# First k step of a modulation made by one engine, and a 1024-column normalisation cut in two

**Profiler page.** How to read it: one execution, slowest core, us unless ns; L and a number is a source line. 1 busy time by engine, 2 the same in 40 slices (tenths; PEclk the granted TensorE clock), 3 DMA queues, 4 the chain that set the end, 5 groups by cost and what they waited for, 6 DMA issues and landing times.

```text
span 835.1 us, 12491 instructions
## 1 busy us (share of the span) xinstructions
PE 804.4 (96%) x4692; PEld 712.5 (85%) x4692; DVE 690.8 (83%) x585; ACT 540.1 (65%) x564; POOL 30.4 (4%) x48
## 2 busy tenths in 40 slices
PE   4999999999999999999999999999999999999994
PEld 4999788999999888898877888888888888888883
DVE  4998786788889875879378898988989888988997
ACT  5347836534343333766477887869788787978774
POOL 1000000000000000000001000000000000000121
PEclk9999999999999999999999999999999999999998
DMA  9999685599899996399938999999999999999991
GB/s 338 412 420 369 230 318 186 190 364 363 320 371 382 375 347 262 126 352 421 423 130 319 402 343 421 345 412 352 405 401 369 409 338 425 352 414 379 376 383 50
DMA packets 46649, 283.79 MB, mean 340 GB/s; under 512 B 6012, under 2 KB 6015, under 8 KB 19988
## 3 DMA queue, kind: packets, MB, share of 16 engines
q1 hardware_dynamic: 41002, 269.06, 83.2%
q0 software_dynamic: 3440, 12.08, 3.6%
q10 hardware_dynamic: 2170, 2.13, 0.9%
HBM read 258.09 MB, written 25.17 MB: 339 GB/s over the span
## 4 chain that ended last, share of the span: by engine, by line
PE 84%; DVE 7%; ACT 4%; issue 2%; DMA 2%; SPq 0%; DVEq 0%; ACTq 0%
PE ps L2136 10%; PE ps L2137 10%; PE ps L2141 10%; PE ps L1682 7%; PE ps L1685 7%; PE ps L1684 7%; PE ps L2153 5%; PE ps L2154 5%; PE ps L2159 5%; PE ps L1649 4%; PE ps L1647 4%; PE ps L1648 4%; DMA ring<-in_ada_w 2%; DVE w_lo L1022 2%; PE ps L2168 1%
## 5 line engine op out<-in xcount | busy, mean ns | idle before, releaser
L1481 DVE TENSOR_TENSOR w_lo<-ring,w_hi 128x2048 fp32r<-128x2048 f32 (+1 forms) x96 | 209.7, 2201 | 34.4 <-ACT w_hi L897 33.5
L559 ACT ACTIVATE w_hi<-ring 128x2048 fp32r<-128x2048 f32 (+1 forms) x58 | 110.2, 1900 | 151.8 <-PE ps L1685 93.7
L897 ACT ACTIVATE w_hi<-ring 128x2048 fp32r<-128x2048 f32 (+1 forms) x96 | 175.9, 1841 | 20.8 <-PE ps L2141 13.5
L1022 DVE TENSOR_TENSOR w_lo<-ring,w_hi 128x2048 fp32r<-128x2048 f32 (+1 forms) x58 | 131.7, 2271 | 45.9 <-ACT w_hi L559 45.7
L1682 PE MATMUL ps<-hT_hi,w_hi 128*128 128x256 f32 x512 | 146.0, 285 | 1.8 <-DVE hT_lo L1095 1.5
L1684 PE MATMUL ps<-hT_lo,w_hi 128*128 128x256 f32 x512 | 144.9, 283 | 0.0
L1685 PE MATMUL ps<-hT_hi,w_lo 128*128 128x256 f32 x512 | 144.9, 283 | 0.0
L1682 PEld LDWEIGHTS ps<-hT_hi,w_hi 128*128 128x128 f32 x512 | 98.2, 192 | 3.1 <-issue 2.2
L2136 PE MATMUL ps<-w_hi,xe_hi 128*128 128x512 f32 (+1 forms) x256 | 98.3, 384 | 1.9 <-DVE xe_lo L1562 1.9
L1684 PEld LDWEIGHTS ps<-hT_lo,w_hi 128*128 128x128 f32 x512 | 98.2, 192 | 0.2 <-issue 0.2
L1685 PEld LDWEIGHTS ps<-hT_hi,w_lo 128*128 128x128 f32 x512 | 98.2, 192 | 0.0
(11 more groups left out here) (345 smaller groups left out, 1404.6 us busy)
## 6 DMA issues: line engine op xcount, KB each, us to landing
ring<-in_moe_w_gu SPq DMA_DIRECT2D x64, 1024.0 KB, 6.5
ring<-in_ada_w SPq DMA_DIRECT2D x48, 1024.0 KB, 6.9
ring<-in_moe_w_down SPq DMA_DIRECT2D x40, 1024.0 KB, 7.9
ring<-in_moe_w_gu SPq DMA_DIRECT2D x32, 768.0 KB, 8.6
ring<-in_ffn_w_gu SPq DMA_DIRECT2D x22, 1024.0 KB, 5.9
ring<-in_sb_w_in SPq DMA_DIRECT2D x12, 1024.0 KB, 9.7
ring<-in_ffn_w_down SPq DMA_DIRECT2D x11, 1024.0 KB, 7.3
x_rows<-blank SPq DMA_DIRECT2D x1, 8704.0 KB, 27.9
```

The costliest lines, as they stand in the source:

```text
L559: act.activation(w_hi[m % 2][:, 0:cols_n], ring[n % R][:, 0:cols_n], ACT.Copy).then_inc(hi_done, 1)
L897: act.activation(m_hi[k % NB][:, 0:n_c], ring[(N0 + k) % R][:, 0:n_c], ACT.Copy).then_inc(hi_done, 1)
L1022: dve.tensor_tensor(w_lo[m % 2][:, 0:cols_n], ring[n % R][:, 0:cols_n], w_hi[m % 2][:, 0:cols_n].bitcast(F32), ALU.subtract).then_inc(free ...
L1481: dve.tensor_tensor(m_lo[k % NB][:, 0:n_c], ring[(N0 + k) % R][:, 0:n_c], m_hi[k % NB][:, 0:n_c].bitcast(F32), ALU.subtract).then_inc(free ...
```

**Old kernel.**

| | us |
|---|---|
| median of 3 runs | 836.61 (836.43 to 838.68) |
| the profiled execution | 836.63 |
| its span | 835.1 |
| TensorE busy in it | 804.4 (96%) |
| VectorE busy | 690.8 (83%) |
| ScalarE busy | 540.1 (65%) |
| GpSimd busy | 30.4 (4%) |

**Reference program.**

```python
mod = (cond @ ada_w[layer] + ada_b[layer])[:, None, :]
sh_m, sc_m, g_m, sh_f, sc_f, g_f = jnp.split(mod, 6, axis=-1)
h = _rmsnorm(x, gn[0]) * (1.0 + sc_m) + sh_m
...
x = x + g_m * _rmsnorm(y, gn[1])
h = _rmsnorm(x, gn[2]) * (1.0 + sc_f) + sh_f
...
x = x + g_f * _rmsnorm(y, gn[3])
```

**Change tried.** In each of the three modulations VectorE itself makes `hT_hi` of k = 0 by a copy, subtracts for `hT_lo` of k = 0 straight after, and modulates k = 1 only then. ScalarE's part of the first half loses `upper(0, 1)`. In `normalise`, the second 128 rows are multiplied as two instructions of 512 columns with a semaphore each (`xhat_half` for the first), and for v = 1 and 2 TensorE waits for the first half before the first four transposes of c = 1 and for the second half before the last four.

```diff
             def modulated_first(v, modulate, upper):
                 modulate(2).then_inc(t_act, 1)
-                for k in range(2):
-                    act.wait_ge(t_done, t_before[v] + k + 1)
-                    upper(k, k + 1)
+                act.wait_ge(t_done, t_before[v] + 2)
+                upper(1, 2)
                 act.wait_ge(t_act, 3 * v + 1)
                 upper(2, 3)
                 modulate(3).then_inc(t_act, 1)
...
-            def normalise(u, halves=range(TC)):
-                for c in halves:
-                    rms(u, c)
-                    dve.tensor_scalar(xhat[:, c, :], x[:, c, :], rstd[:, u, c:c + 1], None, ALU.mult)\
-                        .then_inc(xhat_done, 1)
+            def normalise(u):
+                rms(u, 0)
+                dve.tensor_scalar(xhat[:, 0, :], x[:, 0, :], rstd[:, u, 0:1], None, ALU.mult).then_inc(xhat_done, 1)
+                rms(u, 1)
+                for h in range(2):
+                    half = slice(512 * h, 512 * h + 512)
+                    dve.tensor_scalar(xhat[:, 1, half], x[:, 1, half], rstd[:, u, 1:2], None, ALU.mult)\
+                        .then_inc(xhat_done if h else xhat_half, 1)
...
                 if first_half:
-                    for k in range(2):
-                        modulate(k).then_inc(t_done, 1)
-                    for k in range(4):
+                    modulate(0).then_inc(t_done, 1)
+                    dve.wait_ge(t_done, t_before[v] + 1)
+                    dve.tensor_copy(hT_hi[:, 0, :], t32[:, 0, :]).then_inc(hThi, 1)
+                    lower(0, 0, 1)
+                    modulate(1).then_inc(t_done, 1)
+                    for k in range(1, 4):
                         lower(k, k, k + 1)
...
-                    pe.wait_ge(xhat_done, TC * v + c + 1)
+                    if v and c:
+                        pe.wait_ge(xhat_half, v)
+                    else:
+                        pe.wait_ge(xhat_done, TC * v + c + 1)
                     for b in range(4):
+                        if v and c and b == 2:
+                            pe.wait_ge(xhat_done, TC * v + c + 1)
                         for a in range(2):
```

More of the change, by code:

```diff
@@ L330, in trunk @@
         x_done = sem("x_done")
-        xhat_done = sem("xhat_done")
+        xhat_done, xhat_half = sem("xhat_done"), sem("xhat_half")
         tr_done = sem("tr_done")
```

**Forecast.** TensorE's list was taken to bound the kernel, with the second product's wait for `w_lo` deciding at each modulation. Delays of 0.77 + 0.77 + 0.38 = 1.92 us on 836.6 gave 838.5 us, range 836.9 to 839.5.

**After the run.** The edit hardly moved the run time (+0.34%).

The changed kernel takes 839.8 us (median of 6 runs, 838.98 to 841.13) where the kernel before took 836.6 beside it; the ratio is 1.0034, 95% interval 1.0024 to 1.0044. It is slower by a third of a per cent. I had forecast 838.5, with 839.5 as the top of the range. The sign is right; the size is too small by 1.3 us, and this median lies 0.3 us above the range and 0.7 us above the 839.1 up to which I had put the likeliest case. The profiled execution took 839.14, with a span of 837.3.

The account below looks back on a forecast made before the run.

Parts of the forecast that it names:

- the likeliest case: Whole kernel: the forecast as worked out, 837.9 to 839.1 us, chance 0.62.
- What bounds the kernel: At each modulation the second product's start, set by the next piece's `w_lo`, fixes TensorE's position; no slack downstream absorbs a delay.
- The copy: VectorE's 256-column cast of k = 0 in each modulation: 0.28 us, bounds 0.21 and 0.43.
- k = 1 later: VectorE's modulations of k = 0 and 1 start 1.22 us apart in place of 0.45; k = 1 ends 0.77 us later.
- The places: TensorE's restart at the second product comes 0.77 us later at v = 0, 0.77 at v = 1, 0.38 at v = 2.
- The other signs: First product earlier by 0.1, 0.1 and 0.7 us; TensorE's wait for `w_lo` 0.8, 1.1 and 1.3 us.
- The halves: `normalise` in halves: transposes unchanged at v = 1, about 0.25 to 0.3 us earlier at v = 2, k = 0 gaining 0.07.
- The first product decides: Rival: the second product has slack, so earlier first products save 0.9 us together, 835.7 us; chance 0.08.
- Part of it is absorbed: Rival: delay at one modulation vanishes, 837.8 us, or at two, about 837.0; chance 0.15.
- a load falls behind: Rival at v = 0: later-freed slots delay a 1 MB load by 2.5 us, 841 us; 0.15 shared with a milder form.
- The clock is no rival of weight: TensorE idles at most 1.3 us in a place and the granted clock stays at 1.00; no chance of its own given.
- The sum: Delays at the three modulations, 0.77 + 0.77 + 0.38 = 1.92 us, added to 836.6 give 838.5 us.

Follow-up runs that it names:

- r11: Kernel before with VectorE's copy of k = 0 at v = 0 alone, no halves, plus nine idle-time TensorE matmuls in the routing stretch: 837.36 us.
- r2: The changed kernel with the copies alone, the second 128 rows normalised whole instead of in halves: 838.99 us, ratio 1.0027 to the kernel before.
- r3: The changed kernel with the halves alone, ScalarE rounding k = 0 as in the kernel before: 836.73 us, ratio 0.9997 to the kernel before.
- r4: The changed kernel with VectorE's copy of k = 0 placed behind the modulation of k = 1: 838.48 us, runs in two groups.
- r10: Kernel before with the next piece's low part ahead of the last two subtractions at v = 1 and 2, plus nine idle-time matmuls: 836.08 us, ratio 0.9985.
- r1: The changed kernel measured again, nothing altered: 839.05 us, ratio 1.0029 to the kernel before.
- r9: The changed kernel plus nine idle-time TensorE matmuls in the routing stretch to keep the clock: 839.04 us.
- r5: The changed kernel with the next piece's low part made ahead of the last two subtractions at v = 1 and 2: 837.32 us.
- r8: Kernel before with copy and halves at v = 2 alone, low part ahead at v = 1 and 2, nine idle-time matmuls: 835.71 us, ratio 0.9985.
- r12: Kernel before with nine idle-time matmuls and five one-column memsets at the start of VectorE's list: 836.97 us.
- r7: Kernel before with nine idle-time TensorE matmul steps added ahead of two waits in the routing stretch and experts: 836.72 us.

**Why the prediction was right, and where it fell short.**

- **What bounds the kernel**: right. Before, `w_lo` sets TensorE's position at v = 1 and 2 and comes just in time at v = 0; in the changed kernel it sets it in all three places, and a delay there moves the end; r11 shows 0.81 us at v = 1 and at v = 2 from one place.
- **The copy**: taken at 0.28 us, measured 0.29 in all three places. The Trainium skill, "VectorE: DVE Perf Modes", section on the TRN2 errata, gives the 58 cycles that I weighed and says two lines on that this formula is too low and that the fixed term as measured is about 150. By that the copy is (150 + 128) / 0.96 GHz = 0.29 us, an estimate by the page, and the rows agree with it and not with 0.19. The 512 elements that the same section advises are met by the two halves, so what I held against both edits speaks only against the copy; the halves take 0.88 us together where the whole took 0.75.
- **k = 1 later**: "1.22 us in place of 0.45"; the rows show 1.24. ScalarE's wait was to be 1.2, 1.1 and 0.6 us and is 1.20, 1.11 and 0.59.
- **The places**: 0.77, 0.77 and 0.38 were forecast, 0.80, 0.79 and 0.39 came, 1.98 in place of 1.92. r2 and r3 show that it is the copies; r4 that it is not their length but their place ahead of k = 1. The other signs came out in kind: TensorE's first product starts 0.12, 0.15 and 0.67 us earlier (0.1, 0.1 and 0.7), net of the delay from the places ahead, and its wait for `w_lo` is 0.68, 1.15 and 1.13 (0.8, 1.1 and 1.3).
- **The halves**: nothing at v = 1, and at v = 2 a wait that shrinks by 0.26 us (forecast 0.25 to 0.3) and a gain that doesn't arrive. r3 confirms both.
- **The first product decides**: rightly given little. It comes true only if `w_lo` is made early, as r10 does.
- **Part of it is absorbed, a load falls behind**: neither in the three places. The DMA share from 26.10 to 46.50 is 1.02 at 415 GB/s after as before. A late load stands in the chain of r3, whose profiled execution is 0.7 us above its median, but near the end of the kernel and without the copies.
- **"The clock is no rival of weight"**: this is the step of the reasoning that failed. I looked at the waits around the three modulations, where the granted clock stays at 1.00, and not at the routing stretch, 80 us on, which the change doesn't touch but where TensorE waits 1.04 and 1.86 us. Three of the six runs after are at 840.15 to 841.13, the others at 838.98 to 839.44, and the median lies between them. The clock accounts for two of the three; for 840.15 the cause stays open, and with one high run less the median would have been 839.4, inside the range. The one row in my hands that could have told me was the range of the runs shown, 836.43 to 838.68, with a median at its lower edge: one run in three was 2 us off, and I treated it as noise.
- **The sum**: I took the time around the span as fixed, at 1.5 us. This term, put at nothing without a reason, is 0.38. With 1.98 in the trace it gives 836.63 + 2.36 = 838.99, within 0.1 of r1 and r9. So the undisturbed cost of the change is 2.3 to 2.4 us, of which 1.92 were foreseen in mechanism and size. That the first median lay outside the range and the repeated ones (839.05, 839.04) inside it is chance on both sides: the upper part of the range was meant for dearer places, not for time around the span.

**What to carry to other kernels.**

When two engines pass work back and forth, look at what stands between a result that the other engine waits for and the engine that makes it. A cheap instruction taken over from the idle partner costs its whole length and that of all that comes along with it, if it is put ahead of the next hand-over, and next to nothing behind it (r4: 0.19 us at v = 1, regained by v = 2). Ask also which wait is last: a wait removed in front of a later one (the halves, the first product) gives nothing until the later one moves, and then the gain ends at the next name in line (r5, r8). And when a few tenths of a per cent matter, sort the single runs first: two groups 2 us apart shift a median by as much as a small change does (r4: 838.48 where the undisturbed runs lie below 837.1).

**What the runs showed of the hardware that I had not expected.**

**The granted clock falls in a stretch that is busy on average.** From 425 to 445 us TensorE is busy for 16.82 of 20 us, yet after two waits of 1.04 and 1.86 us, with a group of 3.81 us of matmuls between them, the clock falls to 0.50 in some executions and not in others of the same kernel. It falls now on the group between the waits, and costs about nothing, now on the experts' first matmuls, and costs some 1.6 us. What decides between them no run shows. The Trainium skill, "TensorE: Matmul & The Clock Gate", "What's actually happening", says of the clock's rise at a kernel's start that its point differs from run to run of the same kernel. No run here shows that at the start; they show it of a fall in the middle of the work (31 of 109 runs), and that short idle-time matmuls in both waits take this scatter away (1 of 66, and that one at an undisturbed clock) at no cost that the medians show.

**The time around the span has steps.** It was 1.51 to 1.56 us in eight profiled executions with 585 to 588 recorded instructions on VectorE, and 1.88 to 1.92 in six with 590, r12 among them. The timed runs agree without an exception, with the span to 0.1 us: 1.83 to 1.97 in the 57 runs of the six kernels with 590, 1.46 to 1.59 in the 76 of the seven others and in the 103 of the kernel before in the later jobs. The timed runs of r2 (588) and r1 (590) fit: their lowest are 838.27 and 838.82, although their restarts at v = 2 are equal within 0.05 us. Five memsets of 0.06 us each that move nothing in the trace cost 0.36 us in this way. Where the step lies (588 or 590, or at some length of the program that these counts only follow), and what is done in that time, stays open; so does whether the other engines' lists have such steps. The 18 matmul records that r7 adds to TensorE's list changed it by 0.05 us at most.
